# Small experts' chunks: plain transposes by matrix, and the sum of high and low halves on VectorE

### What is the reference?

```python
def swiglu(h, w1, w3, w2):
    return (jax.nn.silu(h @ w1) * (h @ w3)) @ w2

def moe_swiglu(h, w_router, w1, w3, w2):
    ...
    logits = (xt @ w_router).astype(jnp.float32)
    top_logits, top_idx = lax.top_k(logits, TOP_K)
    gates = jax.nn.softmax(top_logits, axis=-1)
    ...
    def expert_block(args):
        x_blk, e = args
        return swiglu(x_blk, w1[e], w3[e], w2[e])
    ...
```

### What was edited?

Each matrix of a small chunk is now transposed whole, by four plain transposes of 128 x 128 against the identity, into the bank that it came from: w1's into SUP right after w3's second slot, w3's into SGATE where the fold was. The two halves then lie in columns 0 to 63 and 64 to 127 of each block. VectorE adds them with a `tensor_reduce` over a pair axis: w1's into `s_silu`, on which ScalarE applies silu in place; w3's into `s_act`, which it then multiplies with silu's result, both from SBUF. The next chunk's w1 waits for the first sum (`s_ad`), its w3 for the product (`s_ac`). The gather of the next small expert's rows uses bank SUP in place of SGATE, and a small step (`places`) that needs bank 7 moves to the start of a w3.

```diff
@@ -193,9 +193,9 @@
 PLACES_C = 22
 CS, BS = range(NSMALL * NCH), range(NCH)
-GROUP_PE = steps_at(*[(s_at(c), ("sT", c)) for c in CS], *[(s_at(NCH * j - 1), ("rows", j)) for j in range(1, NSMALL)],
+GROUP_PE = steps_at(*[(AT["S", "w3", c, 1], ("sT1", c)) for c in CS], *[(s_at(c), ("sT3", c)) for c in CS], *[(s_at(NCH * j - 1), ("rows", j)) for j in range(1, NSMALL)],
                     *[(b_at(ch), ("bT", ch)) for ch in BS], *[(sum_at(j) + 3, ("sum", j)) for j in range(NSMALL - 1)],
-                    (s_at(PLACES_C), ("places", 0)), (sum_at(NSMALL - 1), ("next", 0)),
+                    (sum_at(NSMALL - 1), ("next", 0)),
                     (G_SLOTS, ("sum", NSMALL - 1)))
 GROUP_ACT = steps_at((2, ("y0", 0)),
                      *[(AT["S", "w1", c, 1] + 2, ("s1", c)) for c in CS], *[(AT["S", "w3", c, 1] + 2, ("s3", c)) for c in CS],
...
@@ -205,12 +205,13 @@
                      *[(sum_at(j) + 2, ("raw", j)) for j in range(NSMALL - 1)],
                      *[(sum_at(j) + 5, ("sum", j)) for j in range(NSMALL - 1)],
                      (G_SLOTS, ("next", 0)), (G_SLOTS, ("raw", NSMALL - 1)))
-GROUP_DVE = steps_at(*[(s_at(c) + lag(c), ("act", c)) for c in CS], *[(s_at(NCH * j - 1) + 2, ("rows", j)) for j in range(1, NSMALL)],
+GROUP_DVE = steps_at(*[(AT["S", "w3", c, 1] + lag(c), ("add", c)) for c in CS],
+                     *[(s_at(c) + lag(c), ("act", c)) for c in CS], *[(s_at(NCH * j - 1) + 2, ("rows", j)) for j in range(1, NSMALL)],
                      *[(s_at(c) + lag(c) + 1, ("lo", c)) for c in CS],
                      *[(AT["B", "w3", ch, 1] + 2, ("bact", ch)) for ch in BS], *[(b_at(ch) + 2, ("blo", ch)) for ch in BS],
                      *[(AT["B", "w2", ch, 1] + 2, ("bsum", ch)) for ch in BS],
                      (14, ("gates", 0)), (50, ("back", 0)),
-                     (s_at(PLACES_C - 2) + 2, ("select", 0)), (s_at(PLACES_C) + 2, ("places", 0)),
+                     (s_at(PLACES_C - 2) + 2, ("select", 0)), (AT["S", "w3", PLACES_C + 1, 0], ("places", 0)),
                      (G_SLOTS, ("next", 0)))
...
@@ -602,6 +603,10 @@
         PART = SLOT // 2
+
+        def halves(bank):
+
+            return ps[:, bank, :].rearrange("p (k two n) -> p k n two", two=2, n=SMALL)
         def parts_of(i, job=0):
...
@@ -1188,7 +1194,7 @@
                     elif step == "s1":
                         act.wait_ge(st_used, GD + AT["S", "w1", c, 1] + 1)
                         if c:
-                            act.wait_ge(s_tp, c)
+                            act.wait_ge(s_t1, c)
                         nc.scalar.copy(s_up, ps[:, SUP, :]).then_inc(s_out, 1)
                     elif step == "s3":
                         act.wait_ge(st_used, GD + AT["S", "w3", c, 1] + 1)
...
@@ -1196,17 +1202,15 @@
                             act.wait_ge(s_tp, c)
                         nc.scalar.copy(s_gate, ps[:, SGATE, :]).then_inc(s_out, 1)
                     elif step == "silu":
-                        act.wait_ge(s_tp, c + 1)
-                        if c:
-                            act.wait_ge(s_ac, c)
-                        nc.scalar.activation(s_silu, ps[:, SUP, 0:FCH // 2], ACT.Silu).then_inc(s_sl, 1)
+                        act.wait_ge(s_ad, c + 1)
+                        nc.scalar.activation(s_silu, s_silu, ACT.Silu).then_inc(s_sl, 1)
                     elif step == "hi":
                         act.wait_ge(s_ac, c + 1)
                         if c:
                             act.wait_ge(st_used, GD + AT["S", "w2", c - 1, 1] + 1)
                         nc.scalar.copy(sa[:, :, 0:SMALL], s_act.rearrange("p (k n) -> p k n", n=SMALL)).then_inc(s_th, 1)
                     elif step == "rows":
-                        gathered_small(5 + c)
+                        gathered_small(5 + c, SUP)
                     elif step == "raw":
                         act.wait_ge(st_used, GD + sum_at(c) + 1)
                         if c:
...
@@ -1821,18 +1825,26 @@
                     nc.vector.tensor_tensor(ring_lo[:, n % RING, part], ring[:, n % RING, part],
                                             raw(jst_hi[g % JSTAGES][:, part]), ALU.subtract).then_inc(lo_ready, 1)
                 for step, c in GROUP_DVE.get(g, ()):
-                    if step == "act":
-                        dve.wait_ge(s_sl, c + 1)
+                    if step == "add":
+                        dve.wait_ge(s_t1, c + 1)
+                        nc.vector.tensor_reduce(s_silu.rearrange("p (k n) -> p k n", n=SMALL), halves(SUP),
+                                                mybir.AxisListType.X, ALU.add).then_inc(s_ad, 1)
+                    elif step == "act":
+                        dve.wait_ge(s_tp, c + 1)
                         if c:
                             dve.wait_ge(s_th, c)
-                        nc.vector.tensor_tensor(s_act, s_silu, ps[:, SUP, FCH // 2:], ALU.mult)
+                        nc.vector.tensor_reduce(s_act.rearrange("p (k n) -> p k n", n=SMALL), halves(SGATE),
+                                                mybir.AxisListType.X, ALU.add)
+                        nc.vector.drain()
+                        dve.wait_ge(s_sl, c + 1)
+                        nc.vector.tensor_tensor(s_act, s_silu, s_act, ALU.mult)
                         nc.vector.drain().then_inc(s_ac, 1)
                     elif step == "lo":
                         dve.wait_ge(s_th, c + 1)
                         nc.vector.tensor_tensor(sa[:, :, SMALL:], s_act.rearrange("p (k n) -> p k n", n=SMALL),
                                                 raw(sa[:, :, 0:SMALL]), ALU.subtract).then_inc(s_tl, 1)
                     elif step == "rows":
-                        gathered_small(5 + c)
+                        gathered_small(5 + c, SUP)
                     elif step == "bact":
                         dve.wait_ge(st_used, GD + AT["B", "w3", c, 1] + 1)
                         for t in range(TT):
...
@@ -2342,11 +2354,15 @@
                 elif kind != "w2":
                     if kind == "w1" and h == 0:
                         if c:
-                            pe.wait_ge(s_ac, c)
+                            pe.wait_ge(s_ad, c)
                         if c and c % NCH == 0:
                             pe.wait_ge(gx_lo, 5 + c // NCH)
-                    if kind == "w3" and h == 0 and c == PLACES_C + 1:
-                        pe.wait_ge(xidx_ready, 1)
+                    if kind == "w3" and h == 0:
+                        if c:
+                            pe.wait_ge(s_ac, c)
+                        if c == PLACES_C + 1:
+                            places(1)
+                            pe.wait_ge(xidx_ready, 1)
                     bank = SUP if kind == "w1" else SGATE
                     for k in range(4):
                         if k % 2 == 0:
...
@@ -2369,16 +2385,19 @@
                                         c % NCH == NCH - 1 and kk == 3)
                 last.then_inc(st_used, 1)
                 for step, c in GROUP_PE.get(g, ()):
-                    if step == "sT":
-
+                    if step == "sT1":
+                        pe.wait_ge(s_out, 2 * c + 1)
+                        for k in range(4):
+                            last = nc.tensor.transpose(ps[:, SUP, k * P:(k + 1) * P], s_up[:, k * P:(k + 1) * P], ident[:])
+                        last.then_inc(s_t1, 1)
+                    elif step == "sT3":
                         pe.wait_ge(s_out, 2 * c + 2)
-                        for b, part in enumerate((s_up, s_gate)):
-                            for k in range(4):
-                                at = b * (FCH // 2) + k * SMALL
-                                last = mm(ps[:, SUP, at:at + SMALL], part[:, k * P:(k + 1) * P], fold[:], start=True, stop=True)
+                        for k in range(4):
+                            last = nc.tensor.transpose(ps[:, SGATE, k * P:(k + 1) * P], s_gate[:, k * P:(k + 1) * P], ident[:])
                         last.then_inc(s_tp, 1)
                     elif step == "rows":
-                        gather_small(c)
+                        pe.wait_ge(s_ad, NCH * c)
+                        gather_small(c, SUP)
                     elif step == "bT":
                         for t in range(TT):
                             pe.wait_ge(b_ac, TT * c + t + 1)
```

More of the change, by code:

```diff
@@ L724, in build @@
         gx_done, gx_hi, gx_lo = sem("gx_done"), sem("gx_hi"), sem("gx_lo")
+        s_t1, s_ad = sem("s_t1"), sem("s_ad")
         s_out, s_tp, s_sl, s_ac, s_th, s_tl = (sem(n) for n in ("s_out", "s_tp", "s_sl", "s_ac", "s_th", "s_tl"))
@@ L1094, in gathered_hi, with gathered_small @@
                                    ps[:, banks[g], :].rearrange("p (k n) -> p k n", k=4)).then_inc(xh_ready, 1)
-            def gathered_small(n):
+            def gathered_small(n, bank):
                 act.wait_ge(gx_done, n)
-                nc.scalar.copy(sx[:, :, 0:SMALL], ps[:, SGATE, :].rearrange("p (k n) -> p k n", k=KT)).then_inc(gx_hi, 1)
```

(15 more changed lines are left out.)

### What did one profiled run look like?

One profiled execution on the slowest core, in us unless ns is written; L12 is line 12 of the kernel. 1 busy time (PEld: TensorE's weight loads), 2 busy tenths in 40 slices (PEclk: granted clock), 3 DMA queues, 4 the chain that ended last, 5 costly groups with the idle time before them and its releaser, 6 DMA issues.

```text
span 1746.7 us, 24307 instructions
## 1 busy us (share of the span) xinstructions
PE 1661.7 (95%) x8869; PEld 1372.7 (79%) x8869; DVE 1417.7 (81%) x1774; ACT 1048.8 (60%) x1303; POOL 56.9 (3%) x84
## 2 busy tenths in 40 slices
PE   5999988999999989999999999999999999999996
PEld 5988868999988878888767777777777777888875
DVE  4887676788878774798798989888887888988887
ACT  1544432434454444676677778776867787767774
POOL 0000000000000000100000000000000000010110
PEclk9998989999999899899999999999999999999998
DMA  9546555888845564798899989999998999999994
GB/s 307 163 145 193 198 167 189 282 277 278 262 133 181 157 217 145 282 387 309 304 339 350 370 318 369 355 340 349 362 357 332 359 382 366 346 379 368 365 389 166
DMA packets 270309, 503.74 MB, mean 288 GB/s; under 512 B 12646, under 2 KB 113272, under 8 KB 270200
## 3 DMA queue, kind: packets, MB, share of 16 engines
q1 hardware_dynamic: 262736, 489.72, 79.3%
q0 software_dynamic: 3072, 11.01, 1.8%
q10 hardware_dynamic: 4392, 1.57, 0.4%
HBM read 492.84 MB, written 9.44 MB: 288 GB/s over the span
## 4 chain that ended last, share of the span: by engine, by line
PE 47%; issue 42%; DVE 5%; POOL 1%; DMA 1%; ACTq 1%; POOLq 1%; ACT 1%; DVEq 0%; SPq 0%
PE ps L1913 10%; PE ps L1915 9%; PE ps L1914 9%; PE ps L2242 7%; PE ps L2241 6%; DVE lo_ring L1821 3%; PE ps L2378 3%; DMA weight_ring<-in_moe_w_dram 1%; PE ps L2205 1%; PE ps L2243 1%; POOL rstd L839 1%; DVE a_lo L1844 0%; DVE m_act L1840 0%; PE ps L2214 0%; POOL y_back L903 0%
## 5 line engine op out<-in xcount | busy, mean ns | idle before, releaser
L1821 DVE TENSOR_TENSOR lo_ring<-weight_ring,stage_hi 128x1024 fp32r<-128x1024 f32 x420 | 487.6, 1219 | 78.8 <-ACT stage_hi L1182 76.8
L1182 ACT CAST stage_hi<-weight_ring 128x1024 fp32r<-128x1024 f32 x420 | 415.1, 1051 | 32.1 <-DMA weight_ring<-in_moe_w_dram 31.0
L1564 DVE TENSOR_TENSOR lo_ring<-weight_ring,stage_hi 128x1024 fp32r<-128x1024 f32 x252 | 292.0, 1218 | 19.5 <-ACT stage_hi L1111 18.9
L1111 ACT CAST stage_hi<-weight_ring 128x1024 fp32r<-128x1024 f32 x252 | 247.1, 1052 | 43.1 <-DMA weight_ring<-in_moe_w_dram 40.8
L1313 DVE TENSOR_TENSOR lo_ring<-weight_ring,stage_hi 128x2048 fp32r<-128x2048 f32 x81 | 184.8, 2291 | 72.3 <-ACT stage_hi L975 64.7
L1913 PE MATMUL ps<-h_hi,stage_hi 128*128 128x256 f32 x800 | 233.7, 292 | 8.8 <-DVE h_lo L1276 7.0
L1914 PE MATMUL ps<-h_lo,stage_hi 128*128 128x256 f32 x800 | 229.9, 287 | 0.0
L1915 PE MATMUL ps<-h_hi,lo_ring 128*128 128x256 f32 x800 | 229.7, 287 | 0.0
L975 ACT CAST stage_hi<-weight_ring 128x2048 fp32r<-128x2048 f32 x81 | 153.5, 1905 | 123.0 <-DMA weight_ring<-in_w_in_dram 61.8
L1913 PE MATMUL ps<-stage_hi,xe_hi 128*128 128x512 f32 x448 | 182.0, 406 | 4.1 <-DVE lo_ring L1564 2.5
L1915 PE MATMUL ps<-stage_hi,xe_lo 128*128 128x512 f32 x448 | 176.9, 395 | 0.0
(11 more groups left out here) (379 smaller groups left out, 2624.8 us busy)
## 6 DMA issues: line engine op xcount, KB each, us to landing
weight_ring<-in_moe_w_dram SPq DMA_DIRECT2D x336, 1024.0 KB, 7.5
weight_ring<-in_w_mod_dram SPq DMA_DIRECT2D x48, 1024.0 KB, 6.0
weight_ring<-in_w_in_dram SPq DMA_DIRECT2D x36, 1024.0 KB, 5.5
weight_ring<-in_ffn_w_dram SPq DMA_DIRECT2D x33, 1024.0 KB, 6.4
weight_ring<-in_w_out_dram SPq DMA_DIRECT2D x12, 1024.0 KB, 4.9
moe_rows<-y_moe POOLq DMA_DIRECT2D x6, 512.0 KB, 5.2
moe_rows<-y_e POOLq DMA_DIRECT2D x3, 512.0 KB, 7.8
x_tok<-in_x_dram SPq DMA_DIRECT2D x1, 1024.0 KB, 10.9
```

The source lines that it names most:

```text
L1111: nc.scalar.copy(jst_hi[i % JSTAGES][:, part], ring[:, n % RING, part]).then_inc(hi_ready, 1)
L1182: nc.scalar.copy(jst_hi[g % JSTAGES][:, part], ring[:, n % RING, part]).then_inc(hi_ready, 1)
L1564: nc.vector.tensor_tensor(ring_lo[:, n % RING, part], ring[:, n % RING, part], raw(jst_hi[i % JSTAGES][:, part]), ALU.subtract).then_inc(l ...
L1821: nc.vector.tensor_tensor(ring_lo[:, n % RING, part], ring[:, n % RING, part], raw(jst_hi[g % JSTAGES][:, part]), ALU.subtract).then_inc(l ...
```

### What were the times without the change?

| what | value |
|---|---|
| time, median of 3 | 1749.46 us |
| profiled execution: time, span | 1748.32 us, 1746.7 us |
| busy over the span: PE, VectorE, ScalarE | 1661.7, 1417.7, 1048.8 us |
| DMA rate over the span | 288 GB/s |
| folds of the small chunks, first and last start | 867.1, 1463.4 us |
| busy from 850 to 1550 us (700 us): PE, VectorE, ScalarE | 692.0, 597.3, 521.1 us |
| mean DMA share of its fourteen stretches of 50 us | 0.96 |

### What did the forecast say?

The prediction took PE to bound the grouped experts' stage, with the weight stream close behind. Of the 24.3 us PE gets back, about 14 come through: 1749.5 - 14 = 1735.5 us, range 1727 to 1748 us.

### Faster or slower?

The kernel now needs 0.87% less time.

The changed kernel takes 1733.7 us (median of 8 runs, 1724.03 to 1741.29) against 1749.2 us in the same runs before: ratio 0.9913, 95% interval 0.9896 to 0.993. That is 15.5 us faster. The profiled execution has a span of 1731.2 us, before 1746.7 us.

The account below looks back on a forecast made before the run.

Parts of the forecast that it names:

- PE binds the stage, with the weight stream close behind: Grouped experts' stage: PE busy 692.0 of 700 us ends last; mean DMA share 0.96 caps the gain near 24 us.
- PE gets back 24.3 us: Small chunks on PE: 448 fold instructions taking 53.1 us give way to 224 transposes taking 28.8 us.
- 129 ns: Time per transpose of the big expert, 7.2 us for 56, used to forecast 28.8 us for the 224 new ones.
- The earlier transposes add no wait: PE in small chunks: the first matrix's copy is due two slots before the third's, so no wait beyond today's 1.7 us.
- VectorE takes on 38 us and a few for the drain: VectorE in 28 small chunks: two reductions of 686 ns each and a product replace one of 413 ns, 1.37 us more each.
- About 14 of the 24.3 us come through: Whole kernel: about 14 us of PE's 24.3 us saving shows as gain, giving 1735.5 us.
- The forecast's loss of 10 us: Grouped experts' stage: PE's saving beyond the 14 us turns into PE's waits for low halves or weights.
- The way to the other side: Small chunks: VectorE waits twice for transposes, low halves come late, its 38 us show in full: 1763 us; slower 0.13.

### Why was the prediction right, and where not?

The kernel became 15.5 us faster (1749.2 to 1733.7 us), and the main cause is PE's issue time, from one instruction's start to the next. The sixteen fold instructions of a chunk have become eight transposes at the same 109 to 112 ns from start to start, and PE is the engine that ends last in this stage. With folds put back alone in the changed kernel (additions and order kept) the stage of the grouped experts took 617.5 us against 604.4, and the kernel 1743.3 us against 1729.4 on the same chip.

- *PE binds the stage, with the weight stream close behind.* Right for PE: halving its instructions alone, with VectorE's additions left out on both sides, shortened the stage by 17.9 us (613.9 to 596.0). The DMA share then stood at 1.00 over 570 us, which fits the second half; no run tested the stream by itself.
- *PE gets back 24.3 us.* Close: 26.1 us from start to start (47.9 to 21.8). In part that was luck. The forecast divided a group's busy time by its count, and by that measure the new transposes cost 150 ns each and the saving would be 19.5 us. Its 129 ns came from the big expert's transposes, which come in runs of eight and not of four, so that the full 272 ns of the last one weigh less.
- *The earlier transposes add no wait, and no gain was put in for the order.* That they add none held: PE idles 1.3 us before the new transposes, and idled 1.7 us before the folds. That the order gives nothing is the step that failed. With folds and without additions, the new order (the first matrix two slots earlier, a bank for each matrix, the first one released earlier) took 6.4 us off the stage (620.3 to 613.9) and made the kernel 0.9965 (0.995 to 0.998) of before. The traces show what changed with it: ScalarE waited 17.9 us for PE ahead of silu before and 4.0 us then, and PE's loads waited 20.1 us for low halves and then 6.4. The chain between the two (a blocked ScalarE casts later, VectorE subtracts later) is argued from these rows; order, banks and the earlier release were not separated. The changed kernel with the old order alone took 1766.6 us, slower than before, and a stage of 637.4 us, but most of that is not the order's own price: three gathers then waited 13.7 us for a sum of VectorE, and the clock fell to its lower level behind each, which cost some 15 us more (an estimate from the intervals between starts).
- *VectorE takes on 38 us and a few for the drain.* The size was right: 1375 ns a chunk, 38.5 us. That they show only in part was right too: with plain transposes the additions lengthened the stage by 8.4 us (596.0 to 604.4), and with folds by 3.6 us (613.9 to 617.5).
- *About 14 of the 24.3 us come through.* The sum was right, 15.5 us, but not as put together. By the stage it is 6.4 (order and banks) + 17.9 (PE's instructions) - 8.4 (additions) = 15.9 us. About 7 us of PE's saving were lost before any addition: PE's stalls rose from 9.6 to 16.1 us. The DMA share was 1.00 then, but that the stream made these stalls is argued, not tested. The forecast's loss of 10 us was too small, and the uncounted 6.4 us of the order made up for it: two errors that cancel, which is luck.
- *The way to the other side: VectorE can't run ahead, as it waits twice a chunk.* It didn't happen: no addition has an idle time before it. Of the additions' 38.5 us, 20.6 went into time in which VectorE had waited for casts (54.5 us of such waits with the additions taken out, 33.9 with them); before the change these waits were 76.8 us.

### What carries over to other kernels?

When an engine is at its limit, count its instructions and take their cost from start to start, not from a group's busy time over its count. Work moved to an engine with 15% of slack cost here less than a quarter of its length (8.4 of 38.5 us), and less still beside the slower PE with its folds, where VectorE had more slack (3.6 us). Where an in-order engine both feeds the stream and waits for the bound engine within a chunk, place its step where the operand is already there: that, with a bank for each matrix and its earlier release, gave 6.4 us without a cheaper instruction. When a step moves, look for what waits on its result elsewhere: three gathers that waited for a late sum, and the slower clock behind them, cost some 28 us here, against about 4 us left for the old order itself (estimates). Before a part is credited with the whole, run the parts one by one, as two errors of the sum can cancel.

### What did the runs show of the hardware?

- A plain float32 matmul with 64 moving columns is recorded as two instructions, 112 ns apart from start to start, and a transpose with 128 columns as one, at 109 ns. So twice the columns in one instruction took no more time than one half of a fold; the number of instructions decided. The weight loads of the folds last 192 ns each, those of the transposes 140 ns.
- The interval from the start of the last transposing instruction of a group to that of the next float32r matmul is 28 ns behind a transpose and 84 ns behind a fold.
- In the kernel with plain transposes, additions and the old order, PE was busy only 3.06 of 10 us ahead of a gather that waited for a sum; the granted clock was 0.78 in that stretch and 0.54 in the next 10 us. There the gathers' matmuls started 213 ns apart, where 112 ns is their pace in the kernel before, at full clock.
